# Projecting 640 tokens as 320 + 320 instead of 512 + 128 columns

### What does this kernel compute?

```python
def token_mixer(h, ...):
    proj = h @ w_in                      # (tokens, 1024) @ (1024, 7 * 512)
    xr, gr, q_raw, ff, fb, iv, og = jnp.split(proj, ..., axis=-1)
    ...                                  # xr: convolution and the bidirectional RG-LRU (gates, scan)
    y_lru = rmsnorm(h_f + h_b, norm_lru) * jax.nn.gelu(gr)
    y_hg, new_hgrn = hgrn2(q_raw, ff, fb, iv, og, lb, norm_hgrn, s_hgrn)

def hgrn2(q_raw, f_raw_f, f_raw_b, i_raw, g_raw, ...):
    q = heads(jax.nn.silu(q_raw)) * (HG_DK ** -0.5)
    v = heads(i_raw)
    ...                                  # per direction: sigmoid, log, cumsum, exp of f_raw; scores; state
    o = rmsnorm(o_f + o_b, gain)
    o = o.transpose(0, 2, 1, 3).reshape(B, T, D_HGRN) * jax.nn.silu(g_raw)
```

### Which lines change?

Items of Q, OG, FF and FB are done as tokens 0 to 319 in columns 0 to 319 of the first PSUM bank, and tokens 320 to 639 in columns 512 to 831 of the second. GR keeps 512 columns (its context part is done elsewhere), V is done by tiles of 128 tokens as before. The activation reads both halves with one strided access pattern. The order of all other work on TensorE is untouched.

```diff
+HALF = T // 2
...
 def project_sample(item, ks=range(KT)):
...
                 for k in ks:
-                    r = mm(pa[n % 2][:, 0:TS], ring[:, s, k, j * P:(j + 1) * P], hT[:, k, 0:TS], k == 0, k == KT - 1)
+                    c = TS if g == IN_GR else HALF
+                    r = mm(pa[n % 2][:, 0:c], ring[:, s, k, j * P:(j + 1) * P], hT[:, k, 0:c], k == 0, k == KT - 1)
...
 def project_prompt(item):
...
                     for k in range(KT):
-                        r = mm(pa[n % 2][:, TS:T], ring[:, s, k, j * P:(j + 1) * P], hT[:, k, TS:T], k == 0, k == KT - 1)
+                        r = mm(pa[n % 2][:, 512:512 + HALF], ring[:, s, k, j * P:(j + 1) * P], hT[:, k, HALF:T], k == 0, k == KT - 1)
...
 def projected(item):
...
                 src, e = pa[n % 2][:, 0:T], empty[n % 2]
+                halves = pa[n % 2][:, :].rearrange("p (a t) -> p a t", a=2)[:, :, 0:HALF]
                 if g == IN_OG:
-                    A(yT[:, LT + h, :], src, ACT.Silu).then_inc(e, 1)
+                    A(yT[:, LT + h, :].rearrange("p (a t) -> p a t", a=2), halves, ACT.Silu).then_inc(e, 1)
...
                     m = {IN_Q: 2, IN_FF: 0, IN_FB: 1, IN_V: 3}[g]
-                    A(raw[h % 2][m], src, ACT.Silu if g == IN_Q else ACT.Copy).then_inc(e, 1)
+                    dst = raw[h % 2][m]
+                    if g != IN_V:
+                        dst, src = dst.rearrange("p (a t) -> p a t", a=2), halves
+                    A(dst, src, ACT.Silu if g == IN_Q else ACT.Copy).then_inc(e, 1)
```

### Where does the old version spend its time?

The page is one execution under the profiler, slowest core; times in us unless marked ns, Lnnn a source line. Parts: engine busy times, 40 slices in busy tenths (PEclk is TensorE's granted clock), DMA queues, the critical chain, the costliest instruction groups (busy, mean ns, idle before and its releaser), DMA issues.

```text
span 958.9 us, 19027 instructions
## 1 busy us (share of the span) xinstructions
PE 928.9 (97%) x8298; PEld 421.8 (44%) x8298; DVE 517.1 (54%) x1269; ACT 289.7 (30%) x507; POOL 101.5 (11%) x115
## 2 busy tenths in 40 slices
PE   5999999999999999999999999999999999999996
PEld 4555756768667554463222222222222223333332
DVE  4487666663654743764464461753626525453086
ACT  5137756564643824323020200201102002020103
POOL 3200010000000022122101011020020110101000
PEclk9999999999999999999999999999999999999998
DMA  9991014404029343169999999999999999999982
GB/s 326 329 387 61 2 62 157 152 8 174 9 92 378 162 168 144 66 241 336 404 397 401 413 417 410 414 400 412 415 408 414 400 413 427 399 427 415 413 359 111
DMA packets 52930, 276.15 MB, mean 288 GB/s; under 512 B 4400, under 2 KB 12752, under 8 KB 39920
## 3 DMA queue, kind: packets, MB, share of 16 engines
q1 hardware_dynamic: 45744, 253.77, 65.9%
q0 software_dynamic: 5584, 15.89, 5.7%
q10 hardware_dynamic: 1520, 5.28, 1.4%
HBM read 261.91 MB, written 13.01 MB: 287 GB/s over the span
## 4 chain that ended last, share of the span: by engine, by line
PE 78%; DMA 8%; DVE 7%; ACT 3%; issue 3%; POOL 0%; SPq 0%; POOLq 0%; DVEq 0%; ACTq 0%
PE pa L699 43%; PE p L699 34%; DMA ring<-in_w_up_dram 3%; DMA reg_e<-in_w_up_dram 3%; DMA ring<-in_w_ada_dram 1%; ACT reg_c L1374 1%; ACT L1374 1%; ACT reg_d L1374 1%; ACT reg_b L1374 0%; DMA reg_c<-h_rows,row_s 0%; DVE reg_b L2142 0%; DVE reg_a L2246 0%; DVE reg_b L1867 0%; PE p L854 0%; DVE reg_a L2241 0%
## 5 line engine op out<-in xcount | busy, mean ns | idle before, releaser
L699 PE MATMUL pa<-ring,reg_b 128*32 128x512 f32 (+1 forms) x1696 | 249.9, 593 | 1.0 <-DMA ring<-in_w_up_dram 0.8
L699 PE MATMUL p<-ring,reg_b 128*16 128x512 f32 (+1 forms) x1920 | 215.5, 592 | 2.6 <-DVE reg_b L2142 1.5
L699 PE MATMUL pa<-reg_a,ring 128*128 128x512 f32 (+1 forms) x640 | 191.2, 453 | 2.2 <-DVE reg_a L1730 1.5
L699 PEld LDWEIGHTS pa<-ring,reg_b 128*32 128x32 f32 (+1 forms) x1696 | 82.0, 117 | 144.4 <-issue 143.2
L699 PEld LDWEIGHTS pa<-reg_a,ring 128*128 128x128 f32 x640 | 98.3, 191 | 80.1 <-issue 79.9
L699 PEld LDWEIGHTS p<-ring,reg_b 128*16 128x16 f32 (+1 forms) x1920 | 63.2, 102 | 146.2 <-issue 146.2
L2142 DVE STREAM_TRANSPOSE reg_b<-reg_b 32x128 f32<-32x128 f32 x384 | 116.3, 303 | 5.8
L2158 DVE TENSOR_TENSOR reg_b<-reg_b,pa 128x512 f32<-128x512 f32 x16 | 11.0, 688 | 147.0 <-PE pa L699 146.7
L1374 ACT ACTIVATE reg_b<-pa 128x512 f32<-128x512 f32 (+1 forms) x20 | 12.4, 620 | 239.9 <-PE pa L699 239.8
L1374 ACT ACTIVATE reg_b<-reg_d,x_mod 128x128 f32<-128x128 f32 (+1 forms) x112 | 39.4, 439 | 141.0 <-PE p L699 141.0
L1374 ACT ACT_TABLE_LOAD x57 | 73.1, 1283 | 4.6 <-issue 2.8
(11 more groups left out here) (335 smaller groups left out, 937.4 us busy)
## 6 DMA issues: line engine op xcount, KB each, us to landing
ring<-in_w_gate_dram SPq DMA_DIRECT2D x25, 2048.0 KB, 20.9
ring<-in_w_down_dram SPq DMA_DIRECT2D x24, 2048.0 KB, 23.4
ring<-in_w_up_dram SPq DMA_DIRECT2D x22, 2048.0 KB, 21.5
ring<-in_w_ada_dram SPq DMA_DIRECT2D x8, 2048.0 KB
ring<-in_w_in_dram SPq DMA_DIRECT2D x6, 2048.0 KB, 19.1
ring<-in_w_ada_dram SPq DMA_DIRECT2D x8, 1024.0 KB, 14.7
reg_a<-in_w_up_dram SPq DMA_DIRECT2D x4, 2048.0 KB
reg_a<-in_w_gate_dram SPq DMA_DIRECT2D x3, 2048.0 KB
```

What stands on the lines that cost most here:

```text
L699: return nc.tensor.matmul(out, lhsT, rhs, start=start, stop=stop, **kw)
```

### What were the times without the change?

| | |
|---|---|
| time, median of 3 runs | 961.58 us (961.56 to 962.31) |
| the profiled execution's own time | 960.59 us |
| its span in the profile | 958.9 us |
| granted TensorE clock, mean | 0.997 |
| TensorE matmul (PE) busy | 928.9 us, 97% |
| VectorE (DVE) busy | 517.1 us, 54% |
| ScalarE (ACT) busy | 289.7 us, 30% |
| HBM traffic | 287 GB/s over the span |

### What was expected?

From 60 to 345 us the kernel was taken as bound by TensorE's matmul columns, except where it waits for the activation or vector engine. 2.2 + 0.7 - 0.5 = +2.4 us gave 964.0 us, range 962.3 to 965.4.

### What happened to the run time?

The edit hardly moved the run time (+0.37%).

| | before | after |
|---|---|---|
| time, median of 9 runs | 961.48 us (959.32 to 962.68) | 964.52 us (962.91 to 965.78) |
| ratio of the times | | 1.0037, 95% interval 1.0028 to 1.0046 |
| span of the profiled execution | 958.9 us | 963.4 us |
| PE busy | 928.9 us | 928.7 us |

The account below looks back on a forecast made before the run.

Parts of the forecast that it names:

- The number of columns is unchanged, so the matmuls cost the same.: TensorE, 60 to 345 us: two halves of 320 columns, 0.29 us each, cost what 512 and 128 cost.
- About 1.8 us and 0.5 us of idle time ahead of two pairs of gates, the last gates 2.2 us late.: Forget gate 0: LRU gates wait for PSUM released at 93.63 and activations ending at 96.62; last gates 2.2 us late.
- In unit 0 the transposes of the keys have a slack of 1.4 us against a shift of about 2: 0.7 us more.: Unit 0: transposes started at 149.13, weighted keys ready at about 147.7; arriving about 2 us earlier costs 0.7 us more.
- the output gate's longer second half hides nothing: Unit 0, before the state updates: the output gate's second half gets longer but hides no wait; no size given.
- Small gains over the halved items, 0.5 us.: Over the stage, 60 to 345 us: at most a few tenths of a microsecond won, entered as -0.5 us.
- In later even units the slack is over 4 us, nothing is lost.: Later even units: slack over 4 us, so the earlier arrival there adds nothing.
- TensorE is full behind it, so the delay stays.: After the delayed places: TensorE is full, so the summed +2.4 us stays in the kernel's time.
- The way to the other side that the prediction named: Rival: weight loads hold 128-column matmuls, 320 columns hide them, later loads absorb the delay: 961.0 us; no separate chance given.
- The main term: Forget gate 0: the last LRU gates start about 2.2 us late, delaying the chain to the first scores.
- the two small ones: The 0.7 us more at unit 0's transposes and the 0.5 us subtracted for small gains.

### Why was the prediction right?

The prediction was 964.0 us, between 962.3 and 965.4; the kernel took 964.52 us, and 961.48 before.

The main cause: halving moved 192 of 512 columns of each first part behind other work, and at one place that other work could not start earlier. The forget gate item of head 0 is cut by LRU gate matmuls, which need PSUM that ScalarE frees, which in turn waits for VectorE's work on the earlier LRU scans. With 12 matmuls of 320 columns ahead of them TensorE was done in 3.50 us in place of 5.42 us and then idle for 1.98 us, and 0.41 us at the next pair of gates. The work that was not done there came later, in front of the last gates, whose sigmoids began 2.36 us late and opened the chain through ScalarE and VectorE. With this item alone halved the kernel took 963.17 us, ratio 1.0032 (1.0021 to 1.0044), and the first state updates were 2.37 us late, counted from the start of the first LRU gates, as are all delays here. With all items halved but this one it took 960.79 us, ratio 0.9999 (0.9990 to 1.0008).

Point by point:

- *The number of columns is unchanged, so the matmuls cost the same.* Right. In the profile the projections' busy time went from 191.2 to 190.6 us. With all 16 items halved, but matmuls moved ahead of the gates and transposes so that about the same time stood there as before, the kernel took 961.32 us, ratio 0.9999 (0.9990 to 1.0007).
- *About 1.8 us and 0.5 us of idle time ahead of two pairs of gates, the last gates 2.2 us late.* Right: 1.98, 0.41 and 2.36 us. TensorE had matmuls of the same item that needed none of this and stood right behind, and did not do them. This trace shows them starting only after the gates, at 96.16 us. The Trainium skill, page "TensorE: Matmul & The Clock Gate", section "Step-by-step: what each phase is for", says that matmuls stay in program order and only weight loads are pulled ahead; these starts agree with that.
- *In unit 0 the transposes of the keys have a slack of 1.4 us against a shift of about 2: 0.7 us more.* Right in kind, but its parts were not. The transposes waited 0.53 us. Another 0.71 us (1.13 against 0.42 us) was lost earlier, ahead of the LRU sum, where four matmuls of the next item serve as filling; the prediction did not name this place. And the step that the output gate's longer second half hides nothing failed: with it the wait of 0.30 us for the copied modulation sums went, as TensorE came to it later. The waits are thus 0.53 + 0.71 - 0.30 = 0.94 us and not 0.7. With all items halved but the interrupted one, these waits less the savings up to there left 0.65 us at the first updates.
- *Small gains over the halved items, 0.5 us.* Somewhat too small. The waits up to the first updates grew by 1.98 + 0.41 + 0.94 = 3.33 us, and the updates were 2.99 us late, so seven halved items had won 0.34 us. From there to the norm in unit 6, over nine more, the delay fell by 2.99 - 2.64 = 0.35 us. Together this is 0.69 us, 0.04 us for each of the 16 items.
- *In later even units the slack is over 4 us, nothing is lost.* Right: no wait stands ahead of their transposes after.
- *TensorE is full behind it, so the delay stays.* Right: 2.54 us of 2.99 us are still there before the expert rows. The way to the other side that the prediction named, matmuls of 128 columns held up and the delay absorbed later, was real only in its first half, and at 0.04 us per item.

The prediction's sum was 2.2 + 0.7 - 0.5 = 2.4 us. The trace gives 2.39 + 0.94 - 0.69 = 2.64 us, the delay found in unit 6. The main term was right in mechanism and size; the two small ones were each about 0.2 us too small and of opposite sign, so it is luck that they offset each other. The medians differ by 3.0 us; by the ratio and its interval it is 2.7 to 4.4 us (0.0028 and 0.0046 of 961.5). So 0.4 us by the medians, and perhaps more, is not accounted for by these terms. The profiled execution was 0.87 us further behind at its last matmuls than before the expert rows, but the one with the interrupted item alone halved had at that point made up about 0.5 us, so single traces do not settle whether the expert stage adds anything. That stays open.

Where the 0.04 us per item come from can be read from starts. The lines are start us, us, line, operands, form, count. In the kernel before, a query item's first part, the norm's matmuls behind it, an output gate's second part and what follows:

```profile
183.43 7.03 PE L699 MATMUL pa<-reg_a,ring 128*128 128x512 f32 x16
190.30 1.24 PE L699 MATMUL p<-hn,ones 128*128 128x512 f32 x4
...
200.47 1.95 PE L699 MATMUL pa<-reg_a,ring 128*128 128x128 f32 x16
202.26 1.06 PE L699 MATMUL p<-reg_d,reg_c 128*128 128x128 f32 x8
```

After, the same query item's first half:

```profile
187.53 4.47 PE L700 MATMUL pa<-reg_a,ring 128*128 128x320 f32 x16
191.84 1.24 PE L700 MATMUL p<-hn,ones 128*128 128x512 f32 x4
```

From start to start this is 6.87 / 16 = 429.4 ns at 512 columns, 4.31 / 16 = 269.4 ns at 320 and 1.79 / 16 = 111.9 ns at 128. The first two lie (429.4 - 269.4) / 192 = 0.833 ns per column apart, with 2.7 ns over; by the same line 128 columns would take 109.4 ns. The 2.5 ns more, 16 times, are 0.04 us. The Trainium skill, page "TensorE: Matmul & The Clock Gate", section "Wait — 56ns, not 53.3ns?", gives a fixed cost of about 2.5 ns per matmul at the full clock, on top of the columns divided by 2.4 GHz. A column of these float32 matmuls costs twice that, 0.833 ns, at a granted clock of 1.0, so only the fixed part can be compared: the 2.7 ns at 320 and 512 columns are near it, the 5.2 ns at 128 columns are not. The cause of the rest was not tested.

### What carries over to other kernels?

Work that fills a wait is worth its duration at that place, so a change of tile shape that leaves all sums alike can still move time out of a gap and behind it. When one part of an item shrinks, look at each wait between its parts, compare its release time with the new arrival, and move as many steps over the boundary as restore the old duration. Waits that hang on another engine's chain do not come earlier because the filling ends earlier, and what was left out then delays the next work that feeds this chain.

### What did the runs show of the hardware that was not expected?

- Matmuls of 128 columns, each with a weight load of its own, started 111.9 ns apart, 2.5 ns more than the line through 320 and 512 columns gives. That the weight load is the reason was not tested.
- TensorE's weight loads were busy for 441.9 us after against 421.8 us before, though their number (8298) was the same and the mean of one on the projections was 190 ns against 191. This cost no time: with the filling restored they were busy for 441.4 us and the kernel took 961.32 us.
- Reading a halved item from its two PSUM banks with a strided pattern cost ScalarE nothing: 0.70 us for 128x640, as for columns 0 to 639 before.
- The start of the first LRU gates varied from 64.04 to 65.86 us between single executions of kernels that are the same up to there. With effects of 0.5 us, only marks taken from a common start could be compared.
